# Prompt attention in a decoder step: tiles 7 to 4 in rounds of two steps, with turns and values in twos

## The chip, the cores and the metric

The kernel runs on one core of a Trainium2 chip. The core has five engines that work side by side and wait for one another by semaphores: TensorE (PE, matrix products, whose weight loads the profile shows as PEld), VectorE (DVE), ScalarE (ACT), GpSimd (POOL) and SyncE (SP, which issues transfers). The metric is the time of one execution on the device in microseconds. A profile of one execution gives the trace from which rows are shown; its span is the time from its first instruction to its last.

## The reference

One layer of a decoder is computed for a prompt of 1024 tokens and for a sample group of 8 x 8 tokens with caches. The part that matters here is the attention of the prompt. 8 query heads of 64 stand in 2 groups of keys and values; the prompt is 8 tiles of 128 queries. Two of three branches go through the stage that is changed:

```
masked_softmax(q k_sel / 8, causal) v_sel        # every earlier block is selected when SEQ = 1024
masked_softmax(q k_win / 8, 0 <= d < 512) v_win
o = gate_cmp * o_cmp + gate_sel * o_sel + gate_win * o_win
```

The third branch, over compressed blocks, is added as a base product. After the mix come a pooling group, the output projection, norms and a SwiGLU feed-forward network; then everything again for the sample group.

## The kernel before

The whole program is one function, with one stream of instructions for each engine. The prompt's attention is a list of **units**. A unit is a tile of 128 queries, a pair of heads for both groups (`jp`), and a kind, `sel` or `win`. The tiles come in the order 3, 2, 1, 7, 6, 5, 4, 0, and each has four units: sel, win for `jp` 0, sel, win for `jp` 1. A unit has `nb` **steps**, one for each block of 128 keys: tile 7 has 8, 5, 8, 5; tile 6 has 7, 5, 7, 5; tile 5 has 6, 5, 6, 5; tile 4 has four times 5; tiles 3, 2, 1, 0 have 4, 3, 2, 1 for each unit. Steps are numbered from 0 to 131: tile 7 begins at step 36 (`SIDE_STEPS`), tile 6 at 62, tile 5 at 86, tile 4 at 108, tile 0 at 128.

Scores are computed in **subs**: one head pair member of a unit, in chunks of at most four blocks, so a unit of more than four blocks has four subs and each row of it is split in two. For every sub:

- PE `scores` (L930): six matmuls, f16 in three parts, 64 rows each, into one of two pairs of PSUM banks. It waits until `exp` of the sub two before is done.
- DVE `highest` (L1034, L1037, L1040): adds the masks, takes the maximum; for the second chunk of a row also the minimum of two negated maxima, two elements in a partition (L1043).
- ACT `soften` (L999): two `exp`, with row sums; after a second chunk the factor `shrink` (L1003), which is what the semaphore `p_exp_done` then waits for.
- POOL `share` (L1122 to L1130): joins the sums of a row, waits for DVE's reciprocal (`invert`, L1052), and multiplies the probabilities by gate over sum (L1130, one instruction for each chunk).

Subs run ahead of steps: while a unit's steps go by, `due(u, k)` hands out the subs of the unit after next, at the second, fourth, sixth and eighth step of eight, at the second to fifth of five, at the second, fourth, sixth and seventh of seven, at the second, third, fifth and sixth of six.

For every step t:

- PE `turn` (L943): four f32 transposes of 128 x 128 into bank 4 or 5. It waits for the copy of step t - 2, and at a unit's first step for `share`.
- `save_turned` copies 512 columns from PSUM into one of three buffers `pT`: ACT (L980) before step 36 and at odd steps, DVE (L977) at even ones.
- PE `apply` (L955), called the values: for each of two groups a product with 64 columns of weights and 256 moving columns, f32. It adds into bank 6 or 7 over the steps of a sel and a win unit.

PE's order before is: turn of t, the subs due at t, the values of t - 2, then a piece of side work if one is due at t. The side work is base products and selection for the sample group; its last pieces are due at steps 36, 37, 38 and 42 (L552), and each waits until the one before it is copied out. After the last step of a win unit `mix` (DVE L1063; for tiles 3, 2, 1 ACT L1015) adds the output from PSUM to the base; the values of the next output wait for it when it is in the same bank, which is so up to the first output of tile 6.

Each engine goes through its own list in order. DVE's at step t: the `mix` due, the copy (if t is even), `highest` of the subs due at t, `invert` of those due at t - 2. ACT's: an early `mix`, the copy (if its turn), `soften` of the subs due at t - 1. POOL goes from row to row; when tile 4 is turned (after step 127) it issues the first gathers of the sample group's cache (L1194), then does the last rows of tile 0. After the last values come base products of the pooling group (L809, L810), then another gather, and the sample group.

## Time and profile before

| what | value |
|---|---|
| time, median of 3 executions | 1488.49 us (1484.05 to 1489.71) |
| the profiled execution, its own time | 1487.56 us |
| its span | 1485.8 us |
| PE, PEld busy | 1378.1 us (93%), 934.0 us (63%) |
| DVE, ACT, POOL busy | 933.9 us (63%), 667.7 us (45%), 602.5 us (41%) |
| turn of step 36 to turn of step 127 | 367.52 to 526.12 us |

A row of a timeline gives the start, the time, the engine, the line and operation, what it writes and reads, and how many instructions stand in the row; in brackets is the idle time just before it and the instruction that ended it. The stretches of rows 2 are the two halves of tile 7 and one unit of tile 4. PE's matmuls are pipelined: the time of a row reaches into the next one, so what a set of matmuls takes is read from its start to the start of the next row.

### The profile page before, as it was taken

What the parts mean: (1) busy time and instruction counts of PE and PEld (TensorE: products, weight loads), DVE (VectorE), ACT (ScalarE), POOL (GpSimd) and SP (SyncE); (2) the same over time, 40 slices, a digit from 0 to 9 for tenths busy, and PEclk for the clock granted to TensorE, in tenths of its full rate; (3) what the DMA queues carried; (4) which work ended last, traced back from release to release, by engine and by line L of the source; (5) the groups of instructions that cost most, each with busy time, mean ns of one, the idle gap of its engine ahead of it and who ended that gap; (6) DMA issues with size and microseconds to landing.
All of it is one profiled execution on the core that took longest, in us unless ns stands there. A gap on an engine that the chain in (4) does not pass through costs nothing.

```text
span 1485.8 us, 29400 instructions
## 1 busy us (share of the span) xinstructions
PE 1378.1 (93%) x11340; PEld 934.0 (63%) x11340; DVE 933.9 (63%) x1592; ACT 667.7 (45%) x1499; POOL 602.5 (41%) x554
## 2 busy tenths in 40 slices
PE   6899996887999888998998999999999999999996
PEld 4455552544444445654444888888888888888885
DVE  5587887685788735666578466666666664344333
ACT  5333234656667745656335444444444443321122
POOL 3033353686667730111275343333444331360523
PEclk9999997977999999998998999999999999999998
DMA  9475564000000047666322233332222236995733
GB/s 377 152 257 204 193 212 152 1 1 1 2 1 2 1 191 290 273 259 161 102 90 83 61 88 86 86 86 71 70 69 74 83 86 175 303 266 181 220 140 121
DMA packets 142713, 195.82 MB, mean 132 GB/s; under 512 B 5164, under 2 KB 121360, under 8 KB 139976
## 3 DMA queue, kind: packets, MB, share of 16 engines
q1 hardware_dynamic: 131039, 127.36, 28.0%
q0 software_dynamic: 11520, 67.11, 12.2%
q8 instruction: 66, 1.08, 0.3%
q14 instruction: 32, 0.25, 0.1%
q10 hardware_dynamic: 56, 0.01, 0.0%
HBM read 168.12 MB, written 30.75 MB: 134 GB/s over the span
## 4 chain that ended last, share of the span: by engine, by line
PE 26%; DVE 13%; issue 7%; DMA 6%; ACT 6%; POOL 2%; DVEq 1%; SPq 1%; ACTq 0%; POOLq 0%
PE psum L1971 16%; DVE arena L2398 4%; DMA arena<-in_w_gate 3%; DMA arena<-in_cache_kv_sel,sel_idx 3%; PE psum L1948 3%; DVE arena L2441 2%; ACT arena L2158 2%; DVE arena L2472 2%; PE psum L1220 1%; PE psum L1232 1%; DVE arena L2447 1%; ACT arena L2212 1%; ACT arena L2196 1%; PE psum L1258 1%; POOL arena L1865 1%
## 5 line engine op out<-in xcount | busy, mean ns | idle before, releaser
L1971 PE MATMUL psum<-arena 128*128 128x272 f16 x5544 | 648.2, 279 | 6.1 <-DVE arena L2392 3.7
L1971 PEld LDWEIGHTS psum<-arena 128*128 128x128 f16 x5544 | 537.6, 97 | 115.3 <-ACT arena L2196 4.0
L2398 DVE SCALAR_TENSOR_TENSOR arena<-arena 128x512 f16<-128x512 f32 x154 | 138.6, 930 | 124.8 <-ACT arena L2158 124.8
L2903 PE MATMUL psum<-arena 128*128 128x512 f16 (+1 forms) x768 | 152.2, 356 | 0.0
L2665 POOL DMA_INDIRECT arena<-in_cache_kv_cmp,cmp_idx x64 | 77.9, 1218 | 144.1 <-PE psum L2928 108.7
L1130 POOL TENSOR_TENSOR arena<-arena 128x768 f32<-128x768 f32 (+3 forms) x96 | 131.3, 1382 | 5.0
L999 ACT ACTIVATE arena<-psum,arena 128x384 f32<-128x384 f32 (+3 forms) x192 | 104.5, 552 | 53.6 <-DVE arena L1043 23.0
L2903 PEld LDWEIGHTS psum<-arena 128*128 128x128 f16 x768 | 74.4, 98 | 72.8 <-issue 4.5
L1948 PE MATMUL psum<-arena 128*128 128x512 f16 (+1 forms) x432 | 98.1, 387 | 3.5 <-DVE arena L2343 3.5
L943 PE MATMUL psum<-arena 128*128 128x128 f32 x528 | 90.2, 296 | 9.4 <-POOL arena L1130 9.3
L2529 DVE SCALAR_TENSOR_TENSOR arena<-arena 128x1408 f16<-128x1408 f32 x28 | 59.3, 2124 | 58.9 <-ACT arena L2295 58.9
L955 PE MATMUL psum<-arena 128*64 128x256 f32 x528 | 90.9, 426 | 3.6 <-DVE arena L1063 2.8
L1040 DVE TENSOR_REDUCE arena<-psum 128x2 f32<-128x768 f32 (+3 forms) x96 | 85.6, 891 | 12.3 <-PE psum L930 9.4
L943 PEld LDWEIGHTS psum<-arena 128*128 128x128 f32 x528 | 59.2, 146 | 53.3 <-issue 37.0
L2212 ACT ACTIVATE arena<-arena 128x544 f16<-128x544 f32 (+1 forms) x77 | 50.5, 655 | 91.9 <-DVE arena L2447 59.9
L2158 ACT ACTIVATE arena<-arena 128x512 f16<-128x512 f32 x154 | 89.8, 623 | 2.5 <-DMA arena<-in_w_gate 0.7
L2830 DVE TENSOR_TENSOR arena<-arena 128x1024 f32<-128x1024 f32 x64 | 78.1, 1221 | 18.8 <-DMA arena<-in_cache_kv_cmp,cmp_idx 18.8
L2295 ACT ACTIVATE arena<-arena 128x1408 f16<-128x1408 f32 x28 | 38.3, 1375 | 110.7 <-PE psum L1971 93.3
L1865 POOL TENSOR_TENSOR arena<-arena 128x544 f16<-128x544 f32 (+1 forms) x22 | 25.2, 1145 | 153.1 <-ACT arena L2212 153.1
L930 PE MATMUL psum<-arena 64*128 64x384 f16 (+3 forms) x576 | 64.6, 333 | 22.1 <-ACT arena L1003 11.0
L1354 ACT ACTIVATE arena<-psum 128x512 f32<-128x512 f32 (+2 forms) x104 | 53.0, 557 | 57.2 <-PE psum L1220 37.6
L1948 PEld LDWEIGHTS psum<-arena 128*128 128x128 f16 (+1 forms) x432 | 43.3, 101 | 55.2 <-issue 7.3
(309 smaller groups left out, 1914.6 us busy)
## 6 DMA issues: line engine op xcount, KB each, us to landing
arena<-in_w_down SPq DMA_DIRECT2D x40, 704.0 KB, 8.6
ops_dram<-arena SPq DMA_DIRECT2D x44, 272.0 KB, 2.6
arena<-ops_dram SPq DMA_DIRECT2D x4, 2992.0 KB, 11.0
arena<-in_w_gate SPq DMA_DIRECT2D x22, 512.0 KB, 5.3
arena<-in_w_up SPq DMA_DIRECT2D x22, 512.0 KB, 6.6
arena<-in_x_prompt SPq DMA_DIRECT2D x16, 512.0 KB, 4.7
arena<-in_w_in SPq DMA_DIRECT2D x8, 908.0 KB, 10.6
arena<-in_cache_kv_win SPq DMA_DIRECT2D x8, 512.0 KB, 3.3
```

The source lines that it names most:

```text
L943: ins = pe.transpose(bank(4 + t % 2)[:, (2 * g + jj) * P:(2 * g + jj + 1) * P], u.P[:, jj, g, k * P:(k + 1) * P], ident)
L955: ins = pe.matmul(bank(u.bank)[g * HD:(g + 1) * HD, 0:2 * P], z_all[:, u.k0 + k, u.v0 + g * HD:u.v0 + (g + 1) * HD], pT[t % 3][:, g, :], s ...
L999: ins = nc.scalar.activation(u.P[:, x.jj, g, x.b0 * P:(x.b0 + x.nb) * P], bank(2 * (x.n % 2) + g)[:, 0:x.nb * P], ACT.Exp, bias=neg_m[x.n ...
L1040: ins = nc.vector.tensor_reduce(neg_m[x.n % 4], S, AX, ALU.max, negate=True)
L1130: ins = nc.gpsimd.tensor_tensor(part, part, x[:, c, :].unsqueeze(2).broadcast_to([P, G, nb * P]), ALU.mult)
L1948: ins = pe.matmul(bank(2 * s + h)[0:n, :], mix_slot[s][xp][:, k, 0:n], w_out[wp][:, k, 512 * h:512 * (h + 1)], start=(k == 0 and i == 0), ...
L1971: ins = pe.matmul(out[:, 0:TC], w[wp][:, k, :], x[xp][:, k, c * TC:(c + 1) * TC], start=(first and k == 0 and i == 0), stop=(k == n_k - 1 ...
L2158: nc.scalar.activation(slots[w][name][0], raw_q[name], ACT.Copy, scale=WS).then_inc(w_high, 1)
L2398: nc.vector.scalar_tensor_tensor(slots[w][name][1], raw_q[name], WS, slots[w][name][0], ALU.mult, ALU.subtract).then_inc(w_low, 1)
L2665: nc.gpsimd.indirect_dma_start(raw[k % RAW].rearrange("p c r -> p (c r)"), None, cmp_rows, bass.IndirectOffsetOnAxis(ap=cmp_idx[:, k:k + 1 ...
L2830: step(nc.vector.tensor_tensor(rows.rearrange("p c k g d -> p (c k) g d"), rows.rearrange("p c k g d -> p (c k) g d"), pos.rearrange("p c ...
L2903: ins = pe.matmul(dst[:, 0:n], hT[s][xp][:, k, :], w_in[wp][:, k, c0:c0 + n], start=(k == 0 and i == 0), stop=(k == KD - 1 and i == 2))
```

## The change

`pT` has four buffers. In tiles 7 to 4 two steps of a unit make a round; the last step of a unit of five or seven is a round by itself. In a round PE does the turns of both steps, the subs due at the first, the values of the two steps before, the subs due at the second, and then the side work due at either. In tiles 3, 2 and 1 the order is as it was. In tile 0, and in single rounds of tiles 7 to 4, the values reach to the step just before. `mix` moves one step back in the lists of DVE and ACT, from the third step after a win unit's last to the fourth, where that is at step 36 or later. A copy into `pT` waits for the values of four steps before in place of three.

```diff
-        pT = [rp(G, 2 * P) for _ in range(3)]
+        pT = [rp(G, 2 * P) for _ in range(4)]
...
+        groups = []
+        for u in units:
+            size = 2 if u.i >= 4 else 1
+            groups += [[(u, k) for k in range(k0, min(k0 + size, u.nb))] for k0 in range(0, u.nb, size)]
+        mix_due = {}
+        for u in units:
+            if u.kind == "win":
+                end = u.step0 + u.nb - 1
+                mix_due.setdefault(end + 3 if end + 3 < SIDE_STEPS else end + 4, []).append(u)
...
-                                    pT[t % 3][:, g, :], start=first, stop=last)
+                                    pT[t % 4][:, g, :], start=first, stop=last)
...
-            for t, (u, k) in enumerate(steps):
-                turn(u, k)
-                for x in due(u, k):
+            applied = 0
+            for n, group in enumerate(groups):
+                for u, k in group:
+                    turn(u, k)
+                for x in due(*group[0]):
                     scores(x)
-                if t >= 2:
-                    apply(*steps[t - 2])
-                aside.at(t)
-            apply(*steps[NSTEP - 2])
-            apply(*steps[NSTEP - 1])
+                t = group[-1][0].step0 + group[-1][1]
+                behind = t - 1 if len(group) == 1 and t < SIDE_STEPS else t + 1 - len(group)
+                for m in range(applied, behind):
+                    apply(*steps[m])
+                applied = max(applied, behind)
+                for u, k in group[1:]:
+                    for x in due(u, k):
+                        scores(x)
+                for u, k in group:
+                    aside.at(u.step0 + k)
+            for m in range(applied, NSTEP):
+                apply(*steps[m])
...
-            if t >= 3:
-                eng.wait_ge(pv_done, t - 2)
-            copy(pT[t % 3].rearrange("p g n -> p (g n)"), bank(4 + t % 2)).then_inc(pT_saved[saver(t)], 1)
+            if t >= 4:
+                eng.wait_ge(pv_done, t - 3)
+            copy(pT[t % 4].rearrange("p g n -> p (g n)"), bank(4 + t % 2)).then_inc(pT_saved[saver(t)], 1)
...
-                if t >= 3:
-                    v, m = steps[t - 3]
-                    if v.kind == "win" and m == v.nb - 1:
-                        mix(v)
+                for v in mix_due.get(t, ()):
+                    mix(v)
...
-            for v, m in steps[NSTEP - 3:]:
-                if v.kind == "win" and m == v.nb - 1:
+            for t in range(NSTEP, NSTEP + 4):
+                for v in mix_due.get(t, ()):
                     mix(v)
```

ACT's list takes `mix_due` in the same way for tiles 3, 2 and 1.

## Rows read from the trace of the kernel before

**Rows 1.** The page, part 1: busy time, share and instructions of each engine.

```profile
PE 1378.1 (93%) x11340; PEld 934.0 (63%) x11340; DVE 933.9 (63%) x1592; ACT 667.7 (45%) x1499; POOL 602.5 (41%) x554
```

**Rows 2.** Stretches: length; busy PE, PEld, DVE, ACT, POOL; granted clock; DMA share, GB/s.

```profile
367.50:392.80 25.30, 24.34 (x206) 14.09 (x206) 16.94 (x29) 13.46 (x39) 15.03 (x24) 0.94 0.01 2
392.80:415.60 22.80, 20.20 (x152) 9.75 (x152) 17.30 (x30) 14.31 (x47) 15.02 (x25) 1.00 0.00 1
...
502.70:512.00 9.30, 8.05 (x66) 3.94 (x66) 7.01 (x15) 6.12 (x23) 6.45 (x12) 1.00 0.00 1
```

**Rows 3.** Waits from 371 to 527 us, of PE, then of DVE.

```profile
PE psum L930 <- ACT arena L1003: 7.5, 9, 1.4
PE psum L955 <- DVE arena L1063: 2.8, 2, 1.4
PE psum L930 <- ACT arena L999: 2.0, 6, 1.0
...
DVE arena L1052 <- POOL arena L1123: 9.9, 12, 1.5
```

**Rows 4.** Timeline of PE in tile 7: values, turn, product.

```profile
401.96 0.65 PE L955 MATMUL psum<-arena 128*64 128x256 f32 x4
402.54 0.66 PE L943 MATMUL psum<-arena 128*128 128x128 f32 x4
403.13 0.82 PE L930 MATMUL psum<-arena 64*128 64x512 f16 x6
```

**Rows 5.** The chain that ended last, behind the prompt's attention.

```profile
537.84 2.72 PE psum L955 x12
...
550.71 13.51 DMA arena<-in_cache_kv_sel,sel_idx
```

**Rows 6.** Timeline of PE in the first tiles: side transposes, turn, product.

```profile
262.04 0.66 PE L428 MATMUL psum<-arena 128*128 128x128 f32 x4
262.54 0.60 PE L943 MATMUL psum<-arena 128*128 128x128 f32 x4
263.07 0.82 PE L930 MATMUL psum<-arena 64*128 64x512 f16 x6
```

**Rows 7.** Timeline of PE: values, then a base product.

```profile
345.17 0.65 PE L955 MATMUL psum<-arena 128*64 128x256 f32 x4
345.65 1.04 PE L552 MATMUL psum<-arena 128*64 128x128 f32 x16
```

**Rows 8.** Timeline of PE: turns of steps 36 and 127, product of step 61.

```profile
367.52 1.12 PE L943 MATMUL psum<-arena 128*128 128x128 f32 x4 [3.38 <-POOL arena L1130]
...
415.64 0.50 PE L930 MATMUL psum<-arena 64*128 64x256 f16 x6 [1.00 <-ACT arena L1003]
...
526.12 0.66 PE L943 MATMUL psum<-arena 128*128 128x128 f32 x4
```

**Rows 9.** Timeline of DVE at the change from tile 7 to 6.

```profile
412.72 1.45 DVE L1043 TENSOR_TENSOR arena<-arena 128x2 f32<-128x2 f32 x1
...
417.46 0.16 DVE L1052 RECIPROCAL arena<-arena 128x2 f32<-128x2 f32 x1
...
421.16 0.17 DVE L1052 RECIPROCAL arena<-arena 128x2 f32<-128x2 f32 x1 [0.65 <-POOL arena L1123]
421.25 0.42 DVE L1063 TENSOR_TENSOR arena<-psum,arena 128x256 f32<-128x256 f32 x1
```

**Rows 10.** Timeline of POOL in the same stretch.

```profile
412.25 3.32 POOL L1130 TENSOR_TENSOR arena<-arena 128x1024 f32<-128x1024 f32 x2
...
418.24 2.47 POOL L1130 TENSOR_TENSOR arena<-arena 128x768 f32<-128x768 f32 x2
```

**Rows 11.** Groups of DVE's instructions, 392.8 to 512 us: busy, mean ns.

```profile
L1043 DVE TENSOR_TENSOR arena<-arena 128x2 f32<-128x2 f32 x24 | 12.4, 515 | 0.8
...
L1052 DVE RECIPROCAL arena<-arena 128x2 f32<-128x2 f32 x24 | 3.9, 162 | 8.4 <-POOL arena L1123 8.4
```

**Rows 12.** Timeline of ACT: the copy of the last turn.

```profile
537.87 0.60 ACT L980 ACTIVATE arena<-psum 128x512 f32<-128x512 f32 x1 [3.53 <-PE psum L943]
```

7 lines of the change are left out of this document (3 added, 4 removed).

## The prediction

> **What bounds the kernel now.** I read the page first: TensorE (PE) is busy 93% of the span [rows 1], but that is an average over stages with other limits. Then the busy times by stretch, for the only stage that the change touches. Tiles 7 to 4 run from PE's turn of step 36, at 367.52 us, to that of step 127, at 526.12 us [rows 8]. PE comes nearest to full in the first half of tile 7; in the later stretches VectorE (DVE) is busy three quarters of the time, GpSimd (POOL) and ScalarE (ACT) two thirds to 70%, and none is full [rows 2]. That is the picture of a loop of engines that wait for one another in turn. PE's own waits in this stage come third, and they are few: 7.5 us of products of scores that wait for ACT's `exp` of two products earlier, 2.0 us of the same behind the other form of `exp`, 2.8 us of values that wait for DVE's `mix` [rows 3]. No wait of PE stands at a turned block (`pT`): the copies that the fourth `pT` buffer would give room are never late.
>
> Then the single instructions. Back to back and alternating, a turn takes 0.59 us and the values of a step 0.58 us [rows 4], with the clock granted in full.
>
> Who sets the end? The last values of the stage are on the chain that ended last, and behind them stand the base products, the gather and its transfer of 13.5 us, after which the sample group starts [rows 5]. So what this stage saves by its end should go through to the end of the kernel, one for one. I look at no other stage: the tiles before step 36 keep their order.
>
> **The change, part by part.** 92 steps are made into 40 rounds of two and 12 single steps (tile 7: 12 rounds, tiles 6 and 5: 10 each, tile 4: 8; each five- or seven-step unit ends with a single one).
>
> (1) Turns in twos. Before, a turn is always followed by another kind of product. The trace has two sets of four transposes back to back elsewhere, of a side product and a turn: 262.04 to 262.54 to 263.07 [rows 6], 1.03 us for the two against 2 x 0.59 = 1.18. So a pair saves 0.15 us.
>
> (2) Values in twos. The trace has no two in a row. It has values in front of side products that use the same half-width columns: 0.48 us until the next starts [rows 7] against 0.58. At least 0.10 a pair; at most twice that, if both ends of the second shrink too. I take 0.15, as for the turns, to which the first quartet's 0.48 against 0.50 is near. Together 40 x 0.30 = 12.0 us of PE time; with the bounds of (2), 10 to 14.
>
> The Trainium skill, "TensorEngine Tiling (Array Packing)", Key Properties, says that a change of tiling mode drains TensorE. The trace agrees [rows 4, 6, 7]: what is saved is at the change of kind and not within a kind.
>
> (3) What of the 12.0 reaches the end. This is where I choose. In a five-step unit four products of scores fall due, at its second to fifth step. Take step 61, the last of tile 7. Its product waits 1.00 us for `exp` [rows 8], and in both versions PE has then done the same turns (to 61), the same three products and the same values (to 58): the change moves work before that point, not across it. So this product starts earlier only if `exp` of the one two before it does. From it the trace runs a chain in which PE does not appear: product at 415.64, DVE's maximum and its `invert` at 417.46, POOL's `share` at 418.24 for 2.47 us, the next `invert` at 421.16 after 0.65 of waiting for POOL, `mix` at 421.25, and PE's next values only after that [rows 8 to 10]: 6.0 us that no order of PE shortens. The rest, some 16 us of such a half tile, is PE's, and its rounds save 0.30 each.
>
> But the other end of that stretch is held by POOL too. The two-element minimum of a split row (L1043) lasts 1.45 us at 412.72, under a `share` of two instructions and 3.32 us that began at 412.25 [rows 9, 10]; from 392.8 to 512 us its mean is 515 ns [rows 11]. 24 x (0.515 - 0.16) = 8.5 us of DVE standing still, 0.16 being what a two-element instruction of DVE takes (the `invert` [rows 11]). A PE that comes sooner finds the same `share` and waits longer. DVE's `invert` also waits 9.9 us for POOL over the stage [rows 3].
>
> The Trainium skill, "SBUF — State Buffer", section on who interferes with whom, says that a DVE instruction with two SBUF inputs and a GpSimd instruction that reads SBUF exclude each other for the whole instruction. The long minimum agrees with that rule.
>
> I followed the second half of tile 7 with these durations. PE alone would reach the turn-and-score burst of steps 57 to 61 by 0.8 us sooner; through the minima held by `share` 0.6 remains at step 61's product. In tile 6 the first `mix` is now one step later in DVE's order, behind the copy of step 64, some 0.6 us by ACT's like copy [rows 12]: 0.2 remains there. For the other half tiles of 6 and 5 I take half of PE's own saving of some 0.7, 0.4 each (three). First half of tile 7: six rounds save 1.8, less what follows in (4): 0. Sum: 0.6 + 0.2 + 3 x 0.4 = 2.0 us. Tile 4: its units of 9.3 us [rows 2] are that chain from end to end, 0. Bounds: 0 (all absorbed) and 12.0.
>
> (4) Side products of steps 36 and 37 now follow each other directly; the second waits for ACT's copy of the first. Between nothing and two copies of 512 columns (1.2 us, 0.60 each [rows 12]); I take one and its way, 0.7. Also each product of scores comes one set of four (0.5 to 0.6 us) later against the values. It costs nothing where DVE is still held by POOL or the row before; where DVE is waiting for it, up to 0.59 for each of the nine five-step units with four products: 5.3 us at worst. I take 0 and keep 5.3.
>
> (5) `mix` one step later, fourth `pT`, waits moved to t - 3: DVE and ACT issue the same instructions. Behind the moved `mix` stands the copy of its own step, which PE needs only a round later, so nothing but the 0.6 above.
>
> (6) The end of the stage. From step 122's product to the turn of step 127, PE no longer waits: before, five turns and four sets of values, 5 x 0.59 + 4 x 0.58 = 5.27 us [rows 4]; after, four turns and five sets, but with two pairs of each kind, 4 x 0.59 + 5 x 0.58 - 4 x 0.15 = 4.66: 0.6 less. The gather and tile 0's shares follow that turn. In tile 0 values now follow one step behind, so after the last turn two sets remain, not three: the trace has three sets as x12 in 2.72 us [rows 5], and ACT's copy of the last turn, begun at 537.87, ends at 538.47 [rows 12], during the first of the two. So 2.72 / 3 = 0.9 less, of which I take 0.85.
>
> Sum: 2.0 + 0.6 + 0.85 = 3.45 us less. 1487.56 (the profiled execution, 1.8 us over its span of 1485.8) - 3.45 = 1484.1. The median of 1488.49 is 0.9 us (0.06%) above that execution; I forecast 1484.
>
> **The rivals.**
>
> *All of it comes through.* PE is the bound in the whole stage, and the loop of DVE and POOL gives way. 12.0 + 0.85 = 12.85 less (0.6 is in the 12.0): 1474.7. For it: PE is the busiest engine in every stretch, and no other is over 80%. Against it: the 8.5 us of held minima and 9.9 us of `invert` waits, which grow when PE comes sooner. Between this and the forecast all values are possible; over 7.4 us is where it counts as this case. By the skill's drain rule alone the time would be this one.
>
> *The later products cost more than the pairs save.* Each burst's products reach DVE 0.59 us later; with nine units charged, 5.3 + 0.7 against the tail's 0.85 + 0.6 and none of the 2.0: 4.5 us more, 1492.1. It decides if DVE is idle for want of PE before the second product of a burst. Against it: in the burst of steps 57 to 61 DVE went from `invert` to the next product without a gap for PE, and the order of turn, turn, product brings the second product no later after the first (0.59 + 1.03 against 0.59 + 1.17).
>
> *It does what it says and nothing comes of it.* Waits take up every pair; only the tail is left, 0.85, and the delay of (4) eats that: 1487.
>
> **How the numbers follow.** Forecast (1 to 7.4 us less) 0.55, all through (more than 7.4 less) 0.21, nothing (within 1 us) 0.13, slower 0.11. About 0.5%, 7.4 us, is what a measurement of this kernel can tell from no change. Faster by more: 0.21. Slower by more than 7.4 us needs the whole 5.3 and more: 0.06. The rest, 0.73, is the same. For the range I leave out the last of the gains beyond 11 us less (1476) and the last of the losses beyond 3.5 us more (1491).
>
> **What would show it.** Right: in the stage, pairs of turns take 1.03 us and pairs of values about 1.0; PE's waits for `exp` grow from 9.5 to some 18 us, since the pairs' time turns into waits, with POOL's `share` and the held minimum behind them; the stretch from the turn of step 36 to that of step 127 is 2 to 3 us shorter than 158.6; the last values come as two sets. Wrong: PE's waits stay at 10 us and the stretch falls by 10 (all comes through), or the waits for `exp` grow past 20 us (later products cost), or a pair of values saves nothing, or what the stage saves is lost behind the 13.5 us transfer.

## The result, and the profile after

The changed kernel takes 1497.51 us (median of 8 runs, 1494.82 to 1499.78) against 1489.01 us of the kernel before in the same series: ratio 1.0055 [1.0039, 1.0072]. It is slower, by 8.5 us, where 3 to 5 us of gain were forecast, and outside the range of 1476 to 1491.

The page of the kernel after, part 1 [rows 1]:

```profile
PE 1368.6 (92%) x11340; PEld 938.2 (63%) x11340; DVE 936.6 (63%) x1592; ACT 667.2 (45%) x1499; POOL 606.2 (41%) x554
```

PE is busy 9.5 us less, in a span that is 7.4 us longer (1493.2 against 1485.8): the pairs do shorten PE's work, and what makes the kernel longer is PE standing still. In the code after, the lines are: turn L956, values L968, scores L943, DVE's copy L1001, ACT's copy L1004, `exp` L1023, `shrink` L1027, minimum L1066, `invert` L1075, `mix` L1086, `share` L1151.

From the timeline of PE, the turn of step 36 starts at 366.84 us and that of step 127 at 533.35: 166.51 us against 158.60 [rows 8], 7.9 more. From there to the first product of the pooling group it is 13.87 us against 15.00; all that follows takes 945.98 against 944.68, with the first four of those products at the lower clock (3.5 us from their start to that of the next, against 1.9 before). So the loss lies in the stage that was changed, and it goes to the end; the tail behind the stage gained 1.1 us.

Stretches of the stage, columns as in [rows 2], cut at the turns of steps 49 and 61: steps 36 to 48 (the first half of tile 7), steps 49 to 60, and all from step 61 on. First before:

```profile
367.53:393.87 26.34, 25.36 (x217) 14.50 (x217) 17.89 (x31) 14.53 (x42) 15.76 (x26) 0.94 0.01 2
393.87:413.99 20.12, 18.52 (x141) 8.92 (x139) 14.78 (x25) 11.85 (x38) 12.67 (x21) 1.00 0.00 1
413.99:526.12 112.13, 102.13 (x806) 50.25 (x804) 88.22 (x172) 78.66 (x269) 77.76 (x138) 1.00 0.00 1
```

Then after, with three pieces of the last stretch below:

```profile
366.84:397.04 30.20, 25.25 (x221) 15.10 (x221) 17.76 (x31) 13.96 (x42) 15.81 (x26) 0.95 0.01 2
397.04:415.44 18.40, 16.54 (x136) 9.28 (x134) 13.61 (x25) 11.97 (x36) 11.84 (x21) 1.00 0.00 1
415.44:533.35 117.91, 99.00 (x806) 55.06 (x805) 90.45 (x172) 77.75 (x265) 78.83 (x138) 0.96 0.00 1
417.70:421.10 3.40, 3.15 (x17) 1.54 (x18) 2.07 (x5) 2.81 (x11) 1.20 (x6) 0.50 0.00 0
489.40:492.80 3.40, 3.40 (x20) 1.40 (x17) 1.85 (x4) 1.24 (x4) 1.67 (x4) 0.50 0.00 0
509.90:513.30 3.40, 3.40 (x19) 1.85 (x16) 1.51 (x5) 0.90 (x4) 1.40 (x5) 0.50 0.00 0
```

So 3.9 us are lost in the first half of tile 7, 1.7 are won up to the turn of step 61, and 5.8 are lost behind it. By tiles, from turn to turn, tile 7 takes 4.6 us more than before and tile 5 takes 3.4 more; tiles 6 and 4 are level within 0.3.

The granted clock is the news. In three pieces of 3.4 us it is 0.50, the lower of the two levels (1.2 GHz). Before, the only such piece in the stage is the one that PE brings along at step 36; after has that one too.

PE's waits from 371 to 527 us in the kernel after (who waits for whom; us in total, times, the longest):

```profile
PE psum L943 <- ACT arena L1027: 12.9, 11, 1.9
PE psum L956 <- DVE arena L1001: 4.0, 6, 2.0
PE psum L956 <- ACT arena L1004: 3.0, 3, 1.1
PE psum L968 <- DVE arena L1086: 2.7, 2, 1.4
PE psum L943 <- ACT arena L1023: 1.0, 3, 0.3
PE psum L552 <- ACT arena L621: 0.7, 1, 0.7
```

Against [rows 3]: `exp` 13.9 us, where 9.5 were; `mix` unchanged; and 7.0 us of turns that wait for the copies of turned blocks, of which there was no row before.

The parts of the sum that can be read singly, from the timeline of PE, and then from the chain that ended last:

```profile
372.88 1.09 PE L552 MATMUL psum<-arena 128*64 128x128 f32 x16 [0.70 <-ACT arena L621]
...
404.41 1.08 PE L968 MATMUL psum<-arena 128*64 128x256 f32 x8
405.43 0.82 PE L943 MATMUL psum<-arena 64*128 64x512 f16 x6
406.18 1.09 PE L956 MATMUL psum<-arena 128*128 128x128 f32 x8
407.20 1.08 PE L968 MATMUL psum<-arena 128*64 128x256 f32 x8
```

```profile
544.74 1.91 PE psum L968 x8
...
558.54 13.29 DMA arena<-in_cache_kv_sel,sel_idx
```

A pair of turns takes 1.02 us (406.18 to 407.20), a pair of values 1.02 (404.41 to 405.43). The second side product waits the 0.70 us that term (4) gave it. The last values are two sets. Behind each of the three waits with a slow piece (the first of them is shown) the next pair of values takes 1.90 us:

```profile
417.95 0.82 PE L943 MATMUL psum<-arena 64*128 64x256 f16 x6 [1.84 <-ACT arena L1027]
418.70 1.97 PE L968 MATMUL psum<-arena 128*64 128x256 f32 x8
420.60 1.34 PE L956 MATMUL psum<-arena 128*128 128x128 f32 x8
```

For the whole stage I gave each of the 247 sets of matmuls between the two turns the shortest time from start to start that a set of its kind and neighbours has in any run at the full clock. Before, these sum to 139.5 us, after to 127.1: the pairs save 12.4 (12.0 forecast). What the sets take beyond that at the full clock rose from 17.7 to 31.3 us, and in the slow pieces from 1.4 to 8.2: +13.6 and +6.8. These are estimates, since the shortest time of a set depends on which neighbours are taken as alike; the pairs read singly give the same saving, 80 x 0.15 = 12.0 us.

### The profile page after: what moved, and what is told of

Its sections match the earlier page's. It is cut to its first block, busy times and chain, and to the rows that moved or that the text cites. A ratio compares the mean times of both kernels' runs of the same rounds, so it can differ in the third digit from the quotient of the medians.

```text
span 1493.2 us, 29399 instructions
## 1 busy us (share of the span) xinstructions
PE 1368.6 (92%) x11340; PEld 938.2 (63%) x11340; DVE 936.6 (63%) x1592; ACT 667.2 (45%) x1499; POOL 606.2 (41%) x554
## 3 DMA queue, kind: packets, MB, share of 16 engines
q8 instruction: 66, 1.08, 0.3%
## 4 chain that ended last, share of the span: by engine, by line
PE 33%; DVE 12%; issue 6%; ACT 5%; DMA 4%; POOL 2%; DVEq 1%; SPq 1%; ACTq 0%; POOLq 0%
PE psum L1992 23%; DVE arena L2419 3%; DMA arena<-in_w_gate 2%; DMA arena<-in_cache_kv_sel,sel_idx 2%; PE psum L1969 2%; PE psum L1241 2%; PE psum L1253 2%; DVE arena L2462 2%; ACT arena L2179 1%; DVE arena L2493 1%; PE psum L1279 1%; DVE arena L2468 1%; ACT arena L2233 1%; PE psum L1301 1%; ACT arena L2217 1%
## 5 line engine op out<-in xcount | busy, mean ns | idle before, releaser
L1023 ACT ACTIVATE arena<-psum,arena 128x384 f32<-128x384 f32 (+3 forms) x192 | 104.6, 553 | 68.0 <-DVE arena L1066 33.6
L1151 POOL TENSOR_TENSOR arena<-arena 128x768 f32<-128x768 f32 (+3 forms) x96 | 131.4, 1383 | 5.0
L956 PE MATMUL psum<-arena 128*128 128x128 f32 x528 | 83.4, 294 | 16.4 <-POOL arena L1151 9.3
L943 PE MATMUL psum<-arena 64*128 64x384 f16 (+3 forms) x576 | 65.8, 338 | 26.8 <-ACT arena L1027 16.4
L2851 DVE TENSOR_TENSOR arena<-arena 128x1024 f32<-128x1024 f32 x64 | 78.1, 1220 | 18.2 <-DMA arena<-in_cache_kv_cmp,cmp_idx 18.1
L956 PEld LDWEIGHTS psum<-arena 128*128 128x128 f32 x528 | 60.7, 148 | 45.7 <-issue 19.8
L968 PE MATMUL psum<-arena 128*64 128x256 f32 x528 | 84.4, 428 | 3.5 <-DVE arena L1086 2.7
L1870 POOL TENSOR_TENSOR arena<-arena 128x512 f32<-128x512 f32 x22 | 28.8, 1307 | 120.3 <-DVE arena L2419 120.3
## 6 DMA issues: line engine op xcount, KB each, us to landing
arena<-in_w_in SPq DMA_DIRECT2D x8, 908.0 KB, 11.3
```

Source lines behind the costliest of these rows:

```text
L956: ins = pe.transpose(bank(4 + t % 2)[:, (2 * g + jj) * P:(2 * g + jj + 1) * P], u.P[:, jj, g, k * P:(k + 1) * P], ident)
L968: ins = pe.matmul(bank(u.bank)[g * HD:(g + 1) * HD, 0:2 * P], z_all[:, u.k0 + k, u.v0 + g * HD:u.v0 + (g + 1) * HD], pT[t % 4][:, g, :], s ...
L1023: ins = nc.scalar.activation(u.P[:, x.jj, g, x.b0 * P:(x.b0 + x.nb) * P], bank(2 * (x.n % 2) + g)[:, 0:x.nb * P], ACT.Exp, bias=neg_m[x.n ...
L1151: ins = nc.gpsimd.tensor_tensor(part, part, x[:, c, :].unsqueeze(2).broadcast_to([P, G, nb * P]), ALU.mult)
L2851: step(nc.vector.tensor_tensor(rows.rearrange("p c k g d -> p (c k) g d"), rows.rearrange("p c k g d -> p (c k) g d"), pos.rearrange("p c ...
```

## The experiments

The theories, by the letters of the expectations: **A**, copies of turned blocks come late for the next turns; **B**, the fourth product of a unit comes late; **C**, DVE's minimum is held under POOL's `share`; **D**, the products behind the values are late; **E**, turns in twos cost more than they save; **F**, the slow clock is a cost by itself; **G**, rounds lose in the first half of tile 7, where the side products are; **H**, the moved `mix` makes a copy late. Ratios are to the kernel before, in the same series; its median lies between 1487.24 and 1489.01 us from series to series, so kernels of different series are compared by their ratios (0.001 is 1.5 us). Stage is from the turn of step 36 to that of step 127 in the profiled execution, and slow the time in it at the lower clock, both from that execution's trace. A stage is thus one execution, and the executions of one kernel lie 4 to 9 us apart over the whole; so a difference of stages counts here where the ratios bear it out, and differences of 1 us are not read as an effect.

| run | median us | ratio | stage us | slow us |
|---|---|---|---|---|
| before | 1489.01 | 1 | 158.60 | 3.1 |
| after | 1497.51 | 1.0055 [1.0039, 1.0072] | 166.51 | 13.3 |
| e1_copies_first | 1490.95 | 1.0028 [1.0013, 1.0042] | 162.90 | 10.2 |
| e2_single_behind | 1499.26 | 1.0101 [1.0067, 1.0134] | 170.09 | 18.2 |
| e3_both | 1490.06 | 1.0022 [1.0006, 1.0039] | 162.41 | 10.0 |
| e4_min_one_input | 1490.94 | 1.0025 [1.0012, 1.0039] | 162.23 | 16.3 |
| e5_both_in_front | 1488.79 | 1.0009 [0.9996, 1.0023] | 161.32 | 11.3 |
| e6_turns_only | 1494.75 | 1.0042 [1.0023, 1.0062] | 165.23 | 13.3 |
| e7_values_only | 1485.03 | 0.9990 [0.9974, 1.0005] | 156.18 | 3.1 |
| e8_before_min_one_input | 1484.12 | 0.9987 [0.9972, 1.0001] | 156.12 | 6.3 |
| e9_fill | 1492.49 | 1.0031 [1.0014, 1.0048] | 162.94 | 3.1 |
| e10_first | 1491.77 | 1.0018 [1.0003, 1.0032] | 161.79 | 10.2 |
| e11_values_min | 1489.49 | 1.0010 [0.9998, 1.0022] | 156.97 | 9.7 |
| e12_first_min | 1492.80 | 1.0018 [1.0000, 1.0035] | 162.57 | 13.1 |
| e13_late_rounds | 1482.22 | 0.9960 [0.9944, 0.9975] | 153.42 | 3.2 |
| e14_both_in_front_fill | 1493.06 | 1.0031 [1.0014, 1.0048] | 161.93 | 6.5 |
| e15_first_fill | 1496.93 | 1.0056 [1.0037, 1.0075] | 165.87 | 6.5 |
| e16_late_rounds_min | 1483.79 | 0.9959 [0.9945, 0.9973] | 152.68 | 6.3 |
| e17_changed_late_rounds | 1492.67 | 1.0036 [1.0022, 1.0049] | 163.10 | 13.4 |
| e18_mix_early | 1498.55 | 1.0065 [1.0045, 1.0084] | 169.84 | 20.2 |

**e1.** ACT and DVE go by rounds too: first both copies of a round, then its `exp` or maxima (the same in both lists).

```diff
-            for t, (u, k) in enumerate(steps):
...
-                if saver(t):
-                    save_turned(act, copy, u, k)
-                for x in behind:
-                    soften(x)
-                behind = due(u, k)
...
+            for group in groups:
+                for u, k in group:
+                    t = u.step0 + k
...
+                    if saver(t):
+                        save_turned(act, copy, u, k)
+                for u, k in group:
+                    for x in behind:
+                        soften(x)
+                    behind = due(u, k)
```

> The changed kernel, with DVE's and ACT's lists of tiles 7 to 4 gone through by rounds: both copies of a round (and a mix that is due) first, then the maxima, inverts and exp. Theory A (late copies: the copy of a round's second step stands behind the maximum or the exp of the product that now comes last in a round, and the next turns wait for it): PE's 7.0 us of waits of turns for copies fall under 2 us, and the time falls by 5 to 8 us against the changed kernel, to about 0.999 to 1.002 of before. Theory B (late fourth product: the product of a single round comes one set of four too soon after the one before and waits for exp): the waits of turns go, but the waits of products for exp (14.8 us) stay or take them up; 0 to 3 us less than the changed kernel, about 1.004. Theory C (the loop of DVE's held minimum and POOL's share sets the pace): the waits move, and the time stays within 2 us of the changed kernel.

3.6 us are off the stage, and 0.0027 off the ratio. The waits of turns fall from 7.0 to 1.9 us, and those for `exp` rise from 13.9 to 17.6. So A is half right: most of what the earlier copies give, the later `exp` behind them takes.

**e2.** The product of the single step of a unit behind the values as well.

```diff
-                for x in due(*group[0]):
+                late = len(group) == 1 and group[0][0].i >= 4
+                for x in () if late else due(*group[0]):
                     scores(x)
...
-                for u, k in group[1:]:
+                for u, k in group if late else group[1:]:
```

> The changed kernel, with the product of a single round (the last step of a unit of five or seven) behind the values and not in front of them. Theory A (late copies): the waits of turns for copies stay at 7 us; 0 to 3 us less than the changed kernel, since only the waits of that product shrink. Theory B (late fourth product): ten such waits of 1.1 to 1.9 us fall by about 1 us each and the drops of the granted clock behind the longest go; 8 to 12 us less than the changed kernel, about 0.998 to 1.000 of before. Theory C (held loop): the values fill the wait but the next product or the next mix waits as much longer; within 2 us of the changed kernel.

This is slower still, so B is no remedy: PE's wait moves from the product (`exp` now 4.5 us, 13.9 in the kernel after) to the turns behind it (11.5, from 7.0).

**e3.** Both edits.

> Both edits at once on the changed kernel. Theories A and B together: their gains add, since one takes the waits in front of turns and the other those in front of products; 12 to 18 us less than the changed kernel, 0.993 to 0.997 of before. If one of them alone holds, the result is that of its run within 2 us. Theory C (held loop): 1.003 to 1.006 of before, as the changed kernel.

This is no better than e1 alone.

**e4.** The minimum of two elements, of two SBUF tiles, as two instructions of one element with one SBUF tile and an operand for each partition:

```diff
-                    ins = nc.vector.tensor_tensor(neg_m[x.n % 4], neg_m[x.n % 4], neg_m[(x.n - 1) % 4], ALU.min)
+                    for g in range(G):
+                        ins = nc.vector.tensor_scalar(neg_m[x.n % 4][:, g:g + 1], neg_m[x.n % 4][:, g:g + 1],
+                                                      neg_m[(x.n - 1) % 4][:, g:g + 1], None, ALU.min)
```

> The changed kernel, with DVE's minimum of a split row (two SBUF inputs) made of two instructions of one column, each with one SBUF input and a scalar from a second. Theory C (held loop): the held minima go (the mean of L1066 was over 0.5 us), exp starts sooner, and the time falls by 5 us or more against the changed kernel. Theories A and B without C: DVE saves some us of standing still that other waits take up; 0 to 3 us less, above 1.003 of before. If a held minimum isn't due to the second SBUF input, the pair of instructions still lasts up to 1.4 us under a share.

DVE's group of minima in the stage, of the kernel after and then of e4 (count, us busy, mean ns of one):

```profile
L1066 DVE TENSOR_TENSOR arena<-arena 128x2 f32<-128x2 f32 x28 | 14.8, 529 | 1.0
```

```profile
L1067 DVE TENSOR_SCALAR arena<-arena 128x1 f32<-128x1 f32 x56 | 9.4, 209 | 1.0
```

The new form isn't held, and the stage is 4.3 us shorter (0.0030 of the ratio): in this order of the kernel C is a cost. Most of it was there before the change, as e8 shows below, and in other orders taking it away gains nothing (e11, e12, e16).

**e5.** Both products between the turns and the values.

```diff
-                for x in due(*group[0]):
-                    scores(x)
+                for u, k in group:
+                    for x in due(u, k):
+                        scores(x)
...
-                for u, k in group[1:]:
-                    for x in due(u, k):
-                        scores(x)
```

> The changed kernel, with the product of a round's second step moved in front of the two sets of values, so that both products of a round stand right behind the two turns. Theory D (late products: what costs is that a round's second product reaches DVE two sets of values later, so that its maximum, its exp and the copies behind them are late for the next turns): the waits of turns for copies fall from 7.0 to under 2 us, those for exp fall too, and the time is 8 us or more below the changed kernel, 0.993 to 1.000 of before. Theory E (paired turns: two turns at once bunch the two copies, wherever the products stand): the waits of turns stay near 7 us, and the time within 3 us of the changed kernel. Theory C (held loop of DVE's minimum and POOL's share): within 3 us too, with the waits moved to exp.

5.2 us are off the stage and 0.0046 off the ratio (6.8 us), so the late products do cost. The sign that D gave for it did not come: the waits of turns fall to 4.9 us, not under 2, and those for `exp` stay at 14.6.

**e6.** Turns in twos alone: product, values, product, values behind them.

```diff
-                for m in range(applied, behind):
+                split = behind - 1 if len(group) == 2 else behind
+                for m in range(applied, split):
                     apply(*steps[m])
-                applied = max(applied, behind)
                 for u, k in group[1:]:
                     for x in due(u, k):
                         scores(x)
+                for m in range(max(applied, split), behind):
+                    apply(*steps[m])
+                applied = max(applied, behind)
```

> One part of the change alone: turns in twos as in the changed kernel, the two sets of values one by one around the second product (turn, turn, product, values, product, values). Pairs of values no longer save their 0.15 us (6 us of PE time back on). Theory D (late products): the second product is one set earlier than in the changed kernel, so waits fall by about half of what they rose; 2 us below to 2 us above the changed kernel. Theory E (paired turns): the waits for copies stay and the saving of the values is lost; 2 to 6 us above the changed kernel.

1.3 us are off the stage (0.0013 of the ratio), which is in D's range; E wanted this version 2 to 6 us above the kernel after.

**e7.** Values in twos; turn, product, turn, product, two sets of values. This parts the turns only in the 14 rounds in which a product is due at the first of the two steps (one round of each five-step unit, two of each six-step unit); in the other 26 they stay together.

```diff
-                for u, k in group:
-                    turn(u, k)
+                turn(*group[0])
                 for x in due(*group[0]):
                     scores(x)
+                for u, k in group[1:]:
+                    turn(u, k)
+                    for x in due(u, k):
+                        scores(x)
...
-                for u, k in group[1:]:
-                    for x in due(u, k):
-                        scores(x)
```

> The other part alone: turns one by one, each followed by the product of its step, then the two sets of values together (turn, product, turn, product, values, values). Pairs of turns no longer save their 0.15 us. Theory D (late products): both products stand in front of the values, so the waits of turns for copies are gone; 1 to 6 us below before, 0.996 to 1.000. Theory E (paired turns): no two turns stand together, so the waits are gone too; the same time. So theories D and E are told apart by this run beside the two others: D wants this run and the one with both products in front fast, E wants that one slow and this one fast.

e7 is 10.3 us below after in the stage and has no slow piece but the one of step 36. Both theories wanted that; by the test that was set for e5, e6 and e7 together, the result is nearer to D. But e5 is not all the way: e7 differs from it in those 14 rounds alone and is 5.1 us less in the stage (0.0019 of the ratio, 2.8 us), although it gives up 14 x 0.15 = 2.1 us of pairing there. That difference speaks for E beside D.

**e8.** The edit of e4 on the kernel before.

> The kernel before, with DVE's minimum of a split row made of two instructions with one SBUF input each. Theory C (held loop): before, too, is paced by the minimum that stands still under POOL's share (8.5 us of standing still in tiles 7 to 4); 4 to 9 us below before, 0.994 to 0.997. If PE's order alone sets the pace: within 2 us of before.

2.5 us are off that stage too; the whole, at 0.9987 [0.9972, 1.0001], is just not told from no change.

**e9.** The change, with the turn of the last step of each five-step unit done three times over (the same result), so that PE is not idle ahead of a product that waits:

```diff
-                for g in range(G):
+                for g in [0, 1] * times:
...
-                    turn(u, k)
+                    turn(u, k, 3 if len(group) == 1 and u.nb == 5 and u.i >= 4 else 1)
```

> The kernel after, but the turn of the last, single step of each five-step unit of tiles 7 to 4 is done three times over (12 transposes into the same place, the same result), so that PE has work for about 1 us of the time in which the next product of scores waits for exp. Theory F (the slow clock): the three stretches at half the granted clock behind PE waits of 1.84 to 2.02 us in the kernel after (13.3 us of slow clock in the stage against 3.1 before) come from PE standing still, and they cost some 6 us of the 7.9 by which the stage grew; filled, at least two of the three vanish and the stage is 4 to 7 us shorter than 166.5. Theory D (the products behind the values are late, whatever the clock): the added transposes fall into a wait, so the stage stays at 166.5, or grows by up to 6 us where the turn is not followed by a wait.

The stretch of the stage behind the piece of step 36, and PE's timeline at the longest wait:

```profile
371.10:530.97 159.87, 141.04 (x1218) 83.12 (x1215) 121.33 (x224) 103.47 (x343) 105.21 (x180) 1.00 0.01 1
```

```profile
488.71 0.66 PE L956 MATMUL psum<-arena 128*128 128x128 f32 x4 [2.02 <-DVE arena L1001]
...
489.90 1.08 PE L968 MATMUL psum<-arena 128*64 128x256 f32 x8
```

All three slow pieces are gone, with 80 transposes more, and the stage is 3.6 us shorter (0.0024 of the ratio). Against after, this kernel is 0.95 us ahead behind the first piece (step 68), 2.5 by step 107 and 4.0 at step 117, of which it gives back 0.5. So F holds here, just under the low end of what was expected. It is not one execution's luck: over all executions the mean granted clock is 0.962 in the kernel after (8) and 0.967 in e9 (10), as in the kernel before. The values behind the 2.02 us wait take 1.08 here, at the full clock, with the wait itself unchanged.

**e10.** Product, two turns, product, two sets of values.

```diff
+                if len(group) == 2:
+                    for x in due(*group[0]):
+                        scores(x)
                 for u, k in group:
                     turn(u, k)
-                for x in due(*group[0]):
-                    scores(x)
+                for u, k in group[-1:]:
+                    for x in due(u, k):
+                        scores(x)
...
-                for u, k in group[1:]:
-                    for x in due(u, k):
-                        scores(x)
```

> Rounds of two as product of the first step, two turns, product of the second, two sets of values: both pairs stay, and both products come in front of the values, the first in front of the turns as well. Theory D (what costs is that products come late): the stage falls below that of the kernel with both products between turns and values (161.3 us), to 155 to 158 us, as with values alone in twos (156.2). Theory E (turns in twos bunch the two copies behind which the next turns or the next exp stand): the stage stays at 160 us or above, since the two copies of a pair still fall due at once; PE's turns then still wait 4 us or more for copies.

Both products are early and copies are seldom waited for (2.3 us, where E had 4 or more), and the stage is still 161.8, 5.6 above e7 (0.0028 of the ratio): D is not all, and paired turns cost by another way than the copies. The same place in e10 (DVE, POOL, PE) and in e7 (DVE, POOL, PE) shows one, from the timelines; e10's lines from the copy on are one higher than in the code after:

```profile
475.21 0.69 DVE L1002 COPY arena<-psum 128x512 f32<-128x512 f32 x1 [0.44 <-PE psum L956]
...
477.00 1.31 DVE L1067 TENSOR_TENSOR arena<-arena 128x2 f32<-128x2 f32 x1
...
475.39 2.90 POOL L1152 TENSOR_TENSOR arena<-arena 128x768 f32<-128x768 f32 x2
...
479.78 0.50 PE L943 MATMUL psum<-arena 64*128 64x256 f16 x6 [1.83 <-ACT arena L1028]
```

```profile
469.95 0.41 DVE L1066 TENSOR_TENSOR arena<-arena 128x2 f32<-128x2 f32 x1
...
468.88 2.90 POOL L1151 TENSOR_TENSOR arena<-arena 128x768 f32<-128x768 f32 x2
...
471.83 0.50 PE L943 MATMUL psum<-arena 64*128 64x256 f16 x6 [0.40 <-ACT arena L1027]
```

In e10 DVE's copy waits 0.44 us for a turn of the pair, and the maximum behind it is late by as much. The `share` of POOL's row is two instructions of 1.47 us. In e7 the minimum starts 1.07 us into the `share` and ends with its first instruction (0.41 us); in e10 it starts 1.61 us into it, has missed that end by 0.14 us, and is held to the end of the second (1.31 us). PE's product then waits 1.83 us instead of 0.40. A slow piece of 3.4 us follows.

**e11, e12.** e7 and e10 with the edit of e4.

> Values alone in twos (turns single, each product behind its own turn), with DVE's two-element minimum as two instructions with one SBUF input and a per-partition operand. Theory C (the held minimum is a separate cost, 4.3 us in the kernel after and 2.5 us in the kernel before): the stage is 2 to 4 us below the 156.2 of values alone, 1479 to 1481 us in all. Rival: with values alone in twos PE, not the loop of DVE and POOL, ends most waits, and the stage falls by under 1 us.

> The order product, two turns, product, two sets of values, with the one-input minimum. Theory C: 3 to 4 us below the same order with the held minimum. If theory D holds, that is 1477 to 1480 us, the best of all; if theory E holds, 1482 to 1486 us, behind values alone in twos with the same minimum.

There is no gain in either. In e11, set for set as above, the excess at the full clock fell by 2.9 us against e7 (25.4 to 22.6) and that in slow pieces rose by 3.7 (1.5 to 5.1).

**e13.** e7, with rounds only from the second half of tile 7 on.

```diff
+        ROUNDS_FROM = units[14].step0
...
-            size = 2 if u.i >= 4 else 1
+            size = 2 if u.step0 >= ROUNDS_FROM else 1
...
-                mix_due.setdefault(end + 3 if end + 3 < SIDE_STEPS else end + 4, []).append(u)
+                mix_due.setdefault(end + 3 if end + 3 < ROUNDS_FROM else end + 4, []).append(u)
...
-                behind = t - 1 if len(group) == 1 and t < SIDE_STEPS else t + 1 - len(group)
+                behind = t - 1 if len(group) == 1 and t < ROUNDS_FROM else t + 1 - len(group)
```

> Values alone in twos, and rounds only from step 49 on: the first half of tile 7 (steps 36 to 48, where the side products are) keeps the order of the kernel before. Theory G (rounds cost where the copies of the turned blocks already stand behind the products, and where two side products follow each other: by step 47 all kernels with rounds are 2.0 to 2.7 us behind the kernel before): this loss is gone and what follows keeps the gain of values in twos, so the stage is 153.5 to 154.5 us against 156.2 of values alone, and the whole some 2 us under it, 0.997 to 0.998 of the kernel before. Rival: the later waits take the 2 us back, and the stage stays at 156.

Its first half of tile 7, and from the turn of step 49 to that of step 127:

```profile
366.07:392.47 26.40, 25.41 (x216) 14.56 (x217) 17.89 (x31) 14.53 (x42) 15.76 (x26) 0.94 0.01 2
392.47:519.49 127.02, 112.59 (x945) 62.61 (x943) 103.93 (x196) 89.84 (x306) 90.42 (x158) 1.00 0.00 1
```

The first half takes 26.4 us as in the kernel before (30.2 after), and the rest 127.0 against 132.3. G holds, and this version beats both kernels: 0.9960 [0.9944, 0.9975]. It has the fourth `pT` buffer, the copies' waits moved to t - 3 and, behind step 49, the moved `mix` of the change; so these by themselves are not what made the kernel after slow.

**e14, e15.** e5 and e10 with the fill of e9.

> Both products between the turns and the values, with the turn of the single step of each five-step unit done three times over. Theory F (the slow clock is a cost of its own; the same fill took 3.6 us off the kernel after): the slow stretch behind the 1.8 us wait near step 97 vanishes, and the stage falls from 161.3 to 159 or 160 us. Theory E (turns in twos cost by themselves, clock or not): it does not reach the 156.2 us of values alone in twos. If it does reach 156 to 157, the clock was all that paired turns cost.

> Product, two turns, product, two sets of values, with the same fill in the single step. Theory F: the slow stretch near step 97 vanishes, the one near step 47 stays (no single step stands in front of its wait), and the stage falls from 161.8 to 160 or 160.5 us. Theory E: it stays above 158, with the waits for exp at 15 us or more. If it falls to 157 or less, the clock was the cost of paired turns here.

Both became slower than without the fill (by 0.0022 and 0.0038 of the ratio). In e14 the slow piece near step 97 went and another came behind a wait of 2.00 us at step 102. At step 96, with no slow piece since step 36, it stands 1.5 us behind e7 in the stage, which speaks for a cost of paired turns without the clock, though the added transposes may be a part of it. So F's remedy holds for the kernel after alone. Elsewhere the slow piece moves (e14), or the transposes are not covered by a wait: e15 has less slow clock and is 4.1 us longer, and its steps 61 and 107, which have the fill, last 2.91 us each where e10 has 2.04.

**e16.** e13 with the edit of e4.

> Rounds from step 49 on, values alone in twos, and DVE's two-element minimum as two instructions with one SBUF input each. Theory C (the held minimum): another 1.5 to 3 us less than the same order with the held minimum, a stage of 151 to 152.5 us, the best of all. Rival, from values alone with this minimum (157.0 against 156.2): nothing more, since shorter full-clock waits were paid back there by slow stretches.

From step 49 on it takes 125.2 us, 1.8 less than e13, but up to there 1.0 more; over the runs there is no difference to e13.

**e17.** The change in its own order, with e13's three lines.

> The kernel after with its own order in the rounds (two turns, a product, two sets of values, a product), but rounds only from step 49 on; steps 36 to 48 keep the order of the kernel before. Theory G (the first half of tile 7 is a loss of its own): at step 49 it stands level with the kernel before, and what the kernel after loses from there to step 127 (136.3 us against 132.3 of before) stays, so the stage is about 162.7 us, 3.8 less than after. Rival: of the 3.9 us lost by step 49 the kernel after has 1.7 back by step 61, so only 2.1 come off, 164.4. Either way it stays above the kernel before: what rounds with values alone in twos gain from step 49 on (5.2 us) is then lost by the pairs of turns and the late products alone.

It is level with before at step 49 (26.4 us) and takes 163.1 us in all: 3.4 us of the loss were the first half of tile 7 (0.0019 of the ratio, 2.8 us), and the rest stays.

**e18.** `mix_due` at the end of the unit plus 3 throughout.

> The kernel after with only the copies of finished units (mix) back at three steps behind the unit's end, as in the kernel before. Theory H (the moved mix pushes the copy behind it: the turn of step 102 waits 2.02 us for a copy that stands behind a mix behind a held minimum, and a slow stretch follows): that wait falls under 1.5 us, the slow stretch behind it vanishes, and the stage is 2 to 4 us shorter, 162.5 to 164.5. Rival (the prediction's step: one step later costs nothing): the stage stays at 166 to 167 us.

H falls. The wait at the same turn, from PE's timeline, is shorter than the 2.02 us of the kernel after, though not under the 1.5 expected, and a slow piece still follows:

```profile
492.71 0.66 PE L956 MATMUL psum<-arena 128*128 128x128 f32 x4 [1.68 <-DVE arena L1001]
```

From step 96 to 107 this kernel loses 3.3 us against before where after loses 3.6; of the 3.3 us by which its stage is the larger, 2.0 are there by step 49, with two slow pieces in the first half of tile 7 that after's profile does not have.

## Why the prediction was wrong

**Right.** The pairs save what terms (1) and (2) said: 12.4 us against 12.0, at 1.02 us a pair. The Trainium skill, "TensorEngine Tiling (Array Packing)", Key Properties, says that a change of tiling mode drains TensorE. This trace agrees that the time lies at the change of kind: 1.02 us for a pair against 2 x 0.59 for two turns apart. The side stall of term (4) is 0.70 us, as taken. The tail of term (6) gains 1.1 against 0.85. What the stage loses or saves does go through to the end, and none of it is lost behind the 13.3 us transfer.

**Term (3) failed.** I let 2.0 of the 12.0 through. Set for set, the waits at the full clock took 13.6, more than all of it. At the one place that was followed, the product of step 61, the term held: counted from the turn of step 49, that product comes 0.9 us sooner than before (20.91 against 21.77), where 0.6 was forecast. It failed in the first half of tile 7, put at 0 and measured at 3.9 us more, and in tile 5, put at 0.8 less and measured at 3.4 more (1.5 of it the clock, by e9). Waits took up every pair, as the prediction's third rival had it, and more. The step left out is that the loop of `exp`, minimum and `share` does not only absorb PE's time: it answers to a PE that runs in bursts. In e10 beside e7, 0.44 us late at one copy became 1.4 us at the product. The waits for `exp` grew to 13.9 us, not to the 18 that was named as the sign; 7.0 us of waits for copies came beside them, which the prediction had at none.

**"The copies are never late", and terms (4) and (5).** The statement was true of the order before and did not carry over. In a round, the second turn comes half a microsecond behind the first, and each needs the copy of two steps back. In the kernel after, the four such waits in the first half of tile 7 from PE's timeline, and two rows of ACT's:

```profile
381.20 0.66 PE L956 MATMUL psum<-arena 128*128 128x128 f32 x4 [0.47 <-DVE arena L1001]
382.93 0.66 PE L956 MATMUL psum<-arena 128*128 128x128 f32 x4 [1.07 <-ACT arena L1004]
...
389.64 0.66 PE L956 MATMUL psum<-arena 128*128 128x128 f32 x4 [0.63 <-DVE arena L1001]
391.37 0.66 PE L956 MATMUL psum<-arena 128*128 128x128 f32 x4 [1.07 <-ACT arena L1004]
```

```profile
380.57 0.69 ACT L1023 ACTIVATE arena<-psum,arena 128x512 f32<-128x512 f32 x1 [4.94 <-DVE arena L1066]
...
382.29 0.59 ACT L1004 ACTIVATE arena<-psum 128x512 f32<-128x512 f32 x1
```

The turn of step 43 waits 1.07 us for ACT's copy, which stands in ACT's order behind the `exp` of the product before. The four waits are 3.2 us; with the side stall of 0.7 they are as much as the 3.9 us that the first half lost, of which 3.4 come off in e17. Term (4) took the later products at nothing and kept 5.3 us as the bound; e5, which has them in front, is 5.2 us shorter, up to 3 us of it in slow pieces by the count set for set. Term (5) took the moved `mix` at nothing, and e18 bears that out, though the copy behind it is the longest wait of the stage:

```profile
483.42 0.96 DVE L1063 TENSOR_REDUCE arena<-psum 128x2 f32<-128x768 f32 x1 [0.49 <-PE psum L943]
485.19 0.17 DVE L1075 RECIPROCAL arena<-arena 128x2 f32<-128x2 f32 x1 [0.81 <-POOL arena L1144]
...
486.45 1.02 DVE L1066 TENSOR_TENSOR arena<-arena 128x2 f32<-128x2 f32 x1
487.39 0.41 DVE L1086 TENSOR_TENSOR arena<-psum,arena 128x256 f32<-128x256 f32 x1
487.73 0.68 DVE L1001 COPY arena<-psum 128x512 f32<-128x512 f32 x1
```

DVE waited for a late product, then for POOL, then its minimum was held under the first instruction of a `share`, which runs from 485.99 to 487.46; PE's second turn of the round stands 2.02 us until 488.46.

**What the sum had no term for: the granted clock.** In the kernel after, each slow piece begins within 1 us of the end of a PE wait of 1.84, 2.02 and 1.92 us, and the next pair of values takes 1.90 us, not 1.02. e9 gives their price in this kernel: it comes out of the three places 4.5 us ahead, gives 0.9 back at later waits, and keeps 3.6.

**The account.** Of the 7.9 us in the stage, 3.4 lie in the first half of tile 7 (e17) and 3.6 are the clock (e9; all behind step 61). The 0.9 left is the rest of the stage, where 34 of the 40 rounds saved their time to no effect. The first two rest on single profiles; the ratios, whose intervals are some 2 us either way each, give 2.8 and 3.6. So these two are shown in their order of size, and the 0.9 is not told from nothing. Of the forecast rivals, "the later products cost more" came nearest (1492.1), for a wider reason than it gave. In sum it is the bunching: e13 has each product behind its own turn and in front of the values, and is 9.7 us shorter than e17 (153.42 against 163.10; 0.0076 of the ratio), which has the same rounds from step 49 on in the order of the change. These 9.7 us hold the slow clock that the bunching brings with it (3.2 us at the lower clock against 13.4).

What stays open: how those 9.7 us divide between paired turns and late products. e5 against after (5.2 us) and e7 against e5 (5.1 us) say half each over the whole stage, while the ratios say 6.8 and 2.8 us; and their slow pieces fall in different places, so these differences hold parts of the clock. Why the clock falls behind some waits and not behind others stays open too.

## What to carry to other kernels

PE time saved in a loop of engines shows at the end only if the order still feeds the others evenly: pair what nobody waits for at once (here the values), and the turns only where no product is due between them. Look for the instruction that will wait when two like ones come back to back, even where the trace of before shows no wait at it. Where a change adds waits of PE, look at the granted clock behind them as well, and price what runs there at the lower level.

## What was unexpected in the hardware

PE's clock fell to the lower level inside a stage in which PE was 84% busy (99.00 of 117.91 us), behind waits of 1.8 to 2.0 us; in e11 also behind waits of 0.64 and 1.07 us close together (382.18 and 383.91 us), and not behind each long one (e9 had 2.02 us with none). Executions of one kernel differ: over the 8 of the kernel after, the mean granted clock lies between 0.960 and 0.965, and the longer ones have the lower clock (correlation -0.83; in the other kernels here it lies between -0.96 and 0.12). The Trainium skill, "TensorE: Matmul & The Clock Gate", section "HAM oscillation — how this bites in real kernels", tells of the clock falling while PE waits for transfers. In this trace it comes behind waits for other engines too: 1.90 us for a pair of values behind such a wait, against 1.02.

The two-element minimum on DVE cost 529 ns in the mean as one instruction with two SBUF tiles, and 2 x 209 ns as two with one tile and an operand for each partition. The Trainium skill, "SBUF — State Buffer", section "Who interferes with whom", has such an instruction and a GpSimd instruction that reads SBUF shut each other out; e4 (209 ns) and e8 (210 ns) agree, and in e10 above the held minimum ends 0.02 us behind the `share` that held it. What the new form saved at the full clock came back as slow pieces in e11.
